# Experts taken in an order sorted by their tokens, and part of the gate/up transfers moved ahead of the down transfers

### What does this kernel compute?

```
logits = h @ r_w + r_b                      # (320, 32)
top_v, top_i = top_k(logits, 4)
combine = softmax weights of the 4, else 0
for e in range(32):
    gu = h @ w_gu[e] + b_gu[e]              # w_gu[e]: 1024 x 2048
    gate = min(gu[:, :1024], 7);  up = clip(gu[:, 1024:], -7, 7)
    act = (up + 1) * (gate * sigmoid(1.702 * gate))
    out += combine[:, e] * (act @ w_dn[e] + b_dn[e])    # w_dn[e]: 1024 x 1024
```

### What was edited?

Routing also sorts the experts by their number of tokens. The place in the sequence of each rank is a constant: experts 0 and 1 keep the first two places (their key is made the smallest), then the ranks 4, 31, 5, 30, ... alternate from the light and the heavy end, and the ranks 3 and 2 come last. Comparisons of the keys, two more groups of small matmuls and a running sum turn that into `itemtab` by place, with the expert at each place behind it. SyncE reads the expert's number from the table. The memset of the accumulator moves behind the routing on VectorE. SyncE's order of transfers per place changes too: three gate/up slabs of the next place, the four down slabs of the place before it, then the other five gate/up slabs.

```diff
+    put("tie", np.where(e < 2, e - 1000.0, e / 64.0)[None, :])
+    rank_at = np.array([0, 1] + [4 + i // 2 if i % 2 == 0 else E - 1 - i // 2 for i in range(E - 4)] + [3, 2])
...
+NLEAD = 3
...
-            def expert(e, odd, last1, last2):
-
-                for s in range(IT_SLOTS):
-                    wait_read(s, last2 if s < NAHEAD else last1)
+            def loads(e, slots, odd, last):
+
+                for s in slots:
+                    wait_read(s, last)
                     load(e, s, odd)
+
+            def step_on(place, odd):
+                last = last_item(place - 2)
+                e = expert_at(place)
+                loads(e, range(0, NLEAD), odd, last)
+                loads(expert_at(place - 1), range(DC, IT_SLOTS), odd, last)
+                loads(e, range(NLEAD, DC), odd, last)
+
+            def expert_at(place):
+                at = slice(place + E + 1, place + E + 2) if isinstance(place, int) else ds(place + (E + 1), 1)
+                return sp.value_load(itemtab[0:1, at], min_val=0, max_val=E - 1)
...
-            last0 = last_item(0)
-            for s in range(NAHEAD, IT_SLOTS):
-                wait_read(s, last0)
-                load(1, s, True)
             with sp.Fori(1, E // 2) as pairs:
-                e = pairs * 2
-                expert(e, False, last_item(e - 1), last_item(e - 2))
-                expert(e + 1, True, last_item(e), last_item(e - 1))
+                step_on(pairs * 2, False)
+                step_on(pairs * 2 + 1, True)
+            loads(expert_at(E - 1), range(DC, IT_SLOTS), True, last_item(E - 2))
...
             for s in range(3):
-                last = mm(b[0:E, 0:1], sel[:, s, :], ones[:, 0:1], start=(s == 0), stop=(s == 2))
+                mm(b[0:E, 0:2], sel[:, s, :], ones[:, 0:2], start=(s == 0), stop=False)
+            mm(b[0:E, 1:2], C("tie", 1), ones[0:1, 0:1], start=False, stop=False)
+            for s in range(3):
+                mm(b[0:E, 2:2 + E], ones[:, 0:E], sel[:, s, :], start=False, stop=False)
+            mm(b[0:E, 2:2 + E], ones[0:1, 0:E], C("tie", 1), start=False, stop=True).then_inc(turn_filled, 1)
+            pe.wait_ge(keys_compared, 1)
+            b = open_turn("order")
+            mm(b[0:E, 0:1], smaller[0:E, 0, :], ones[0:E, 0:1], start=True, stop=True)
+            for g in range(3):
+                last = mm(b[0:E, 1 + g * E:1 + (g + 1) * E], ones[0:E, 0:E], smaller[0:E, 0, :], start=True, stop=True)
             last.then_inc(turn_filled, 1)
...
-            nc.vector.memset(yacc[:, :, :], 0.0).then_inc(summed, 1)
+            wait_filled(dve, "order")
+            b = bank_of("order")
+            step(TS(at_place[0:E, 0, :], C("rank_at", E), b[0:E, 0:1], None, ALU.is_equal))
+            TS(place_of[0:E, 0, :], b[0:E, 1:97], C("rank_at_col", E), None, ALU.is_equal).then_inc(taken["v"], 1)
+            nc.vector.tensor_tensor_scan(places_upto[0:E, 0, 1:E + 1], ones[0:E, 0:E], at_place[0:E, 0, :], 0.0,
+                                         ALU.mult, ALU.add).then_inc(places_ready, 1)
...
+            nc.vector.memset(yacc[:, :, :], 0.0).then_inc(summed, 1)
```

More of the change, by code:

```diff
@@ L85, in _constants @@
     put("e_col", e[:, None])
-    put("before96", (e[:, None] < np.arange(96)[None, :] % E))
-    put("upto96", (e[:, None] <= np.arange(96)[None, :] % E))
+    put("tie", np.where(e < 2, e - 1000.0, e / 64.0)[None, :])
+    rank_at = np.array([0, 1] + [4 + i // 2 if i % 2 == 0 else E - 1 - i // 2 for i in range(E - 4)] + [3, 2])
+    put("rank_at", np.tile(rank_at, (E, 1)))
+    put("rank_at_col", rank_at[:, None])
     put("first96", (np.arange(96) % E == 0)[:, None])
@@ L144, in _turns @@
     out += [(n, o, bank) for (n, o), bank in zip(owned(routing), (7, 0, 4, 5, 6, 7, 1, 2, 3, 0, 1, 2, 3, 0))]
-    out += list(zip(("count", "place", "posT", "xitems", "xpos", "xcomb"), "vvvvvv", (4, 5, 6, 7, 4, 5)))
+    out += list(zip(("count", "order", "place", "posT", "xitems", "xpos", "xcomb"), "vvvvvvv", (4, 7, 5, 6, 7, 4, 5)))
     return out
@@ L200, in build @@
         ones = sb("ones", [P, P])
-        itemtab = sb("itemtab", [1, E + 1], I32)
+        itemtab = sb("itemtab", [1, 2 * E + 1], I32)
         lbt = sb("lbt", [P, 3, H])
@@ L311, in build @@
         nitems, bounds = rtake(1, 1), rtake(2, 1)
+        smaller, at_place, places_upto = rtake(E, 1), rtake(E, 1), rtake(E + 1, 1)
+        place_of = rtake(96, 1)
         assert roff[0] <= 3 * T
@@ L353, in build @@
         sel_routed, nitems_ready, ohi_ready = sem("sel_routed"), sem("nitems_ready"), sem("ohi_ready")
+        keys_compared, places_ready = sem("keys_compared"), sem("places_ready")
         rexp_wanted, rexp_ready = sem("rexp_wanted"), sem("rexp_ready")
@@ L981, in _ @@
             pe.wait_ge(nitems_ready, 1)
+            pe.wait_ge(places_ready, 1)
             b = open_turn("place")
[L983 to L986, removed]
+            mm(b[0:E, 0:1], places_upto[0:E, 0, 0:E], nitems[0:E, 0, :], start=True, stop=True)
+            mm(b[0:E, 1:2], places_upto[0:E, 0, 1:E + 1], nitems[0:E, 0, :], start=True, stop=True)
+            mm(b[0:1, 2:3 + E], nitems[0:E, 0, :], places_upto[0:E, 0, :], start=True, stop=True)
+            mm(b[0:1, 3 + E:3 + 2 * E], C("e_col", E), at_place[0:E, 0, :], start=True, stop=True).then_inc(turn_filled, 1)
             flip_gathered(0)
@@ L998, in _ @@
             b = open_turn("xitems")
-            mm(b[:, 0:X], startrep[0:E, 0, :], OHI[0:E, :], start=True, stop=True).then_inc(turn_filled, 1)
-            wait_taken(pe, TURN["posT"])
+            mm(b[0:96, X:2 * X], place_of[0:E, 0, :], ohi_from[0:E, :], start=True, stop=True)
+            mm(b[:, 0:X], startrep[0:E, 0, :], ohi_from[0:E, :], start=True, stop=True).then_inc(turn_filled, 1)
+            wait_taken(pe, TURN["xitems"])
             b = open_turn("xpos")
@@ L1612, in _ @@
             TS(bsel[0:96, :], ones[0:96, 0:CAP], C("first96", 96), None, ALU.mult).then_inc(bsel_ready, 1)
+            nc.vector.memset(places_upto[0:E, 0, 0:1], 0.0)
             wait_filled(dve, "count")
-            TS(over[0:E, 0, :], C("thr", E), bank_of("count")[0:E, 0:1], None, ALU.is_lt).then_inc(taken["v"], 1)
+            b = bank_of("count")
+            TS(smaller[0:E, 0, :], b[0:E, 2:2 + E], b[0:E, 1:2], None, ALU.is_gt).then_inc(keys_compared, 1)
+            TS(over[0:E, 0, :], C("thr", E), b[0:E, 0:1], None, ALU.is_lt).then_inc(taken["v"], 1)
             dve.wait_ge(taken["v"], taken_count(TURN["count"]))
             nc.vector.tensor_reduce(nitems[0:E, 0, :], over[0:E, 0, :], AX, ALU.add).then_inc(nitems_ready, 1)
-            nc.vector.memset(yacc[:, :, :], 0.0).then_inc(summed, 1)
+            wait_filled(dve, "order")
[4 more added lines that the diff above has]
+                                         ALU.mult, ALU.add).then_inc(places_ready, 1)
             wait_filled(dve, "place")
             b = bank_of("place")
-            TS(itemtab[0:1, 0:E + 1], b[0:1, 2:3 + E], 1.0, None, ALU.mult)
-            TS(bounds[0:96, 0, :], b[0:96, 0:2], 1.0, None, ALU.mult).then_inc(taken["v"], 1)
+            TS(itemtab[0:1, 0:2 * E + 1], b[0:1, 2:3 + 2 * E], 1.0, None, ALU.mult)
+            TS(bounds[0:E, 0, :], b[0:E, 0:2], 1.0, None, ALU.mult).then_inc(taken["v"], 1)
             dve.wait_ge(taken["v"], taken_count(TURN["place"]))
             TT(startrep[0:E, 0, :], bounds[0:E, 0, 0:1].broadcast_to([E, P]), ones[0:E, :], ALU.mult)
-            step(TS(ohi_from[0:96, :], C("item_no", 96), bounds[0:96, 0, 0:1], None, ALU.is_ge))
-            STT(OHI[0:96, :], C("item_no", 96), bounds[0:96, 0, 1:2], ohi_from[0:96, :], ALU.is_lt, ALU.mult)\
+            step(TS(ohi_from[0:E, :], C("item_no", E), bounds[0:E, 0, 0:1], None, ALU.is_ge))
+            STT(ohi_from[0:E, :], C("item_no", E), bounds[0:E, 0, 1:2], ohi_from[0:E, :], ALU.is_lt, ALU.mult)\
                 .then_inc(ohi_ready, 1)
@@ L1633, in _ @@
             wait_filled(dve, "xitems")
+            TS(OHI[0:96, :], bank_of("xitems")[0:96, X:2 * X], 1.0, None, ALU.mult)
             STT(frow[:, 0, :], bank_of("xitems")[:, 0:X], 1.0, C("item_no"), ALU.mult, ALU.subtract).then_inc(taken["v"], 1)
```

### Where does the old version spend its time?

How to read it: one execution, slowest core, us unless ns; L and a number is a source line. 1 busy time by engine, 2 the same in 40 slices (tenths; PEclk the granted TensorE clock), 3 DMA queues, 4 the chain that set the end, 5 groups by cost and what they waited for, 6 DMA issues and landing times.

```text
span 1464.4 us, 29353 instructions
## 1 busy us (share of the span) xinstructions
PE 1318.3 (90%) x11946; PEld 601.5 (41%) x11947; DVE 509.4 (35%) x1166; ACT 278.1 (19%) x527; POOL 22.8 (2%) x38
## 2 busy tenths in 40 slices
PE   4999999999989998978797999897999879799996
PEld 1656576666653332323132334232343323233342
DVE  3143225223373332323133334232343323144345
ACT  2130013000031221212011222121222111122222
POOL 0000000000000000000000000000000000000000
PEclk8999989879988999989798999998999989899997
DMA  9777341305266999999999999999699999999740
GB/s 389 310 307 305 100 175 62 117 17 187 86 262 238 414 414 415 415 418 419 418 416 417 418 419 418 416 418 418 279 399 409 413 417 418 419 418 392 286 173 36
DMA packets 87457, 471.07 MB, mean 322 GB/s; under 512 B 7984, under 2 KB 8000, under 8 KB 51360
## 3 DMA queue, kind: packets, MB, share of 16 engines
q1 hardware_dynamic: 84416, 460.68, 77.4%
q0 software_dynamic: 2432, 7.75, 1.9%
q10 hardware_dynamic: 576, 2.14, 0.4%
HBM read 465.69 MB, written 4.85 MB: 321 GB/s over the span
## 4 chain that ended last, share of the span: by engine, by line
PE 72%; DMA 16%; SPq 6%; DVE 2%; issue 2%; ACT 1%; DVEq 0%; ACTq 0%
PE bank L948 21%; DMA ring<-in_exp_w_dn 13%; PE bank L645 12%; PE bank L965 12%; SPq L467 6%; PE bank L917 4%; PE bank L903 4%; PE bank L784 2%; PE bank L643 2%; PE bank L827 2%; PE bank L924 2%; DMA arena<-in_exp_w_gu 2%; DMA ring<-in_ada_w 2%; ACT arena L1220 1%; PE bank L957 1%
## 5 line engine op out<-in xcount | busy, mean ns | idle before, releaser
L948 PE MATMUL bank<-arena 128*32 128x512 f32 x1984 | 251.2, 644 | 45.1 <-DMA arena<-in_exp_w_gu 45.0
L965 PE MATMUL bank<-ring,arena 128*32 128x256 f32 x3584 | 219.5, 382 | 32.8 <-ACT arena L1220 18.1
L1671 DVE TENSOR_SCALAR arena<-bank 128x256 f32<-128x256 f32 x56 | 23.8, 425 | 567.9 <-PE bank L948 567.9
L948 PE MATMUL bank<-ring,arena 128*32 128x512 f32 x1600 | 193.3, 628 | 16.7 <-DMA ring<-in_exp_w_gu 16.7
L1665 DVE TENSOR_TENSOR gates<-gates,bank 128x1280 f32<-128x1280 f32 x112 | 166.6, 1488 | 92.1 <-PE bank L917 92.1
L645 PE MATMUL bank<-arena,ring 128*128 128x320 f32 (+1 forms) x592 | 179.3, 464 | 2.0 <-DVE arena L1295 2.0
L965 PEld LDWEIGHTS bank<-ring,arena 128*32 128x32 f32 x3584 | 105.2, 109 | 131.4 <-issue 49.7
L948 PEld LDWEIGHTS bank<-arena 128*32 128x32 f32 x1984 | 56.5, 113 | 215.3 <-DMA arena<-in_exp_w_gu 107.8
L645 PEld LDWEIGHTS bank<-arena,ring 128*128 128x128 f32 (+1 forms) x592 | 118.2, 203 | 64.1 <-issue 24.1
L1217 ACT ACTIVATE arena<-arena 128x256 f32<-128x256 f32 x56 | 23.4, 417 | 458.4 <-DVE arena L1671 458.4
L948 PEld LDWEIGHTS bank<-ring,arena 128*32 128x32 f32 x1600 | 48.3, 112 | 142.3 <-issue 97.7
(11 more groups left out here) (268 smaller groups left out, 915.4 us busy)
## 6 DMA issues: line engine op xcount, KB each, us to landing
ring<-in_exp_w_gu SPq DMA_DIRECT2D x128, 1024.0 KB, 20.3
ring<-in_exp_w_dn SPq DMA_DIRECT2D x128, 1024.0 KB, 11.0
arena<-in_exp_w_gu SPq DMA_DIRECT2D x128, 1024.0 KB, 19.5
ring<-in_ada_w SPq DMA_DIRECT2D x24, 1024.0 KB, 20.8
ring<-in_w_in SPq DMA_DIRECT2D x20, 1024.0 KB, 10.2
ring<-in_w_out SPq DMA_DIRECT2D x4, 1024.0 KB, 7.2
ring<-in_w_in SPq DMA_DIRECT2D x4, 528.0 KB, 10.7
arena<-in_state_hgrn POOLq DMA_DIRECT2D x4, 512.0 KB, 8.2
```

The source lines that it names most:

```text
L948: last = mm(out[part(g), :, :], h2g[:, chunk(k)], w[:, :, columns(g)], start=False, stop=(k == DC - 1), tile_position=(0, CAP * g))
L965: last = mm(banks[2][part(g), HALF:2 * HALF], actT[:, chunk(k)], pair(item_slot(DC + k // 2))[:, k % 2, columns(g)], start=(k == 0), stop= ...
```

### What were the times without the change?

| | before |
|---|---|
| time, median of 3 runs | 1466.72 us (1464.06 to 1467.15) |
| profiled execution, its time and its span | 1466.42 us, 1464.4 us |
| TensorE matmul busy | 1318.3 us, 90% of the span |
| items (matmul groups, line 1671's count) | 56 |
| expert weight transfers | 3 x 128 of 1024 KB |
| HBM read | 465.69 MB |
| TensorE waits for gate/up transfers, odd and even experts | 45.0 us and 16.7 us |
| TensorE waits for down transfers | 14.6 us |

### Did it help?

New time over old: 0.9768, so faster.

The changed kernel takes 1431.92 us (median of 4 runs, 1429.3 to 1435.05) against 1466.54 us for the kernel before in the same comparison: a ratio of 0.9768, with a 95% interval of 0.9741 to 0.9795. That is 34.6 us faster.

The account below looks back on a forecast made before the run. Weight transfers bind most of the expert stage: unstalled end 1373 us, minus 7.5 (lead), plus about 3 (routing), 1369 us; 25 us stalls and 22 to 25 us closing give 1417 us span, 1420 us time, range 1402 to 1442.

Parts of the forecast that it names:

- transfers bind for most of the stage and that their idle time can be won: Expert stage: 963 us of weight transfers against 856 us of TensorE; some 26 us idle around 1040, 1320 and 1360 us.
- 25 us of stalls: Expert stage: allowance for transfers stalling at two- and three-item experts, which take TensorE 30.6 and 45.9 us; 25 us.
- the lead fills 7.5 us: First expert's end: the queue stands until 460.4 us waiting for down slots; three gate/up transfers can fill 7.5 us.
- About 3 us for the longer routing chain: Routing ahead of the experts: the longer chain adds about 3 us, less what the moved memset gives back.
- A closing stretch of 22 to 25 us: End of the kernel: only the last expert's last down matmuls and the closing norm follow, 22 to 25 us.
- The way to slower that I named: Expert stage: lead delays down transfers, TensorE holds up the queue, 2 us at each of 30 experts; 1475 us, slower 0.06.

### Why was the prediction right, and where its sum was off?

I forecast 1420 us, 1402 to 1442, faster; the kernel took 1431.92 us, a ratio of 0.9768 (0.9741 to 0.9795). The direction was right, and so was the mechanism, that transfers set the time once no backlog of TensorE is left behind them. The time lies 12 us above the likeliest value, and the sum was nearer than its terms: the stalls were set 18 us too low, and the start and the closing stretch together some 11 us too high.

**The main cause is the order of the experts; the lead adds to it only in that order.** An expert takes 30.1 us of transfers, and TensorE takes 15.3 us per item of up to 32 tokens; the two had been waiting for each other in turn. Counted from the experts' first gate/up matmul to the last scaling of the output, the stage fell from 1011.9 to 978.9 us, by 33.0 us. Taking the experts by number again, with the lead kept (three gate/up transfers of the next expert issued ahead of the down transfers), gave all of it back (1011.8 us; ratio 1.0019). The new order without the lead kept 21.9 us of it, and the lead on top brought 11.1 us. Which order it is matters as well. Exchanging only one pair of places in the order by number, so that a one-item expert came last, gained 14.8 us, close to one item of TensorE. Sorting from heavy to light with the lead, which also ends light but does not take turns, gained 13.3 us; taking turns on top of the light end gained another 19.6 us. In turn but with a three-item expert last, 11.5 us were left.

**That transfers bind for most of the stage and that their idle time can be won: held, but for less than forecast.** Before, they ran at 317, 338 and 315 GB/s around 1040, 1320 and 1360 us; after, at 402 to 417 GB/s there. Part of the holes only moved to 480 to 720 us, where the three-item experts now stand. The last transfer landed 965.6 us after the first gate/up matmul, against 976.2 us before: 10.6 of the 33.0 us. The larger part, 22.4 us, came behind it: until the last scaling 13.4 us were left, against 35.7 us before, where TensorE was still working off the last expert's two items. The forecast had it the other way round, with the transfers ending 29 us sooner (at 1394 us, 1369 plus 25, against 1423 us) and some 18 us won behind them.

**25 us of stalls: the mis-sized term.** Transfers lacked 37.3 us beside the three three-item experts (480 to 720 us, 348 to 356 GB/s against 418) and 5.8 us in the run of two-item experts from 1040 to 1400 us, 43.1 us in all. I had seen that three items, 45.9 us, exceed an expert's 30.1 us of transfer, but had allowed only 25 us for all stalls, as if the light neighbours absorbed most of it. They didn't: the gate/up transfers two places on wait until the heavy expert's last item has read its slabs, so with one expert of buffering about 12 us of transfer time were lost per heavy expert. Taking turns lowers that only from 15.9 us per heavy expert (47.8 us for three in one block) to 12.4. With one of the three moved to the very end, where nothing is left to transfer, the last transfer landed 11.2 us sooner, but TensorE's backlog behind it cost more.

**That the lead fills 7.5 us in which the queue of transfers stood at the first expert's end: held.** At the start it gave 6.6 us. With the lead taken away and the order kept, the stage took 11.1 us more, 2.2 us of it beside the heavy experts. In the order by number the same lead gave nothing (0.1 us): there TensorE's backlog at the end set the time, and transfers that came earlier only waited longer, at 297 and 258 GB/s where the kernel before had 338 and 315. What the lead is worth thus hangs on the order.

**About 3 us for the longer routing chain: too much, and hidden.** From the copy of the token ranks on VectorE to the first gate/up slab matmul it took 15.7 us against 13.9 us before, 1.8 us more, with the 2.2 us memset moved out of its way. The experts still began 3.3 us earlier in the profiled execution (443.49 against 446.80 us), because the unchanged part ahead was shorter that time; that was luck.

**A closing stretch of 22 to 25 us: it was 18.7 us,** counted from the landing of the last down transfer at 1409.1 us to the end of the span. With the measured stalls and the real start the sum nearly comes out: 1369 us for transfers that never stall (from 460.4 us on 364 of 2.51 us each, less 7.5 us for the lead, plus 3 us for routing), plus 43.1, less 6.3 for the start (3 us allowed for routing, 3.3 us earlier in fact), plus 18.7, is 1424.5 us of span against 1427.8.

**The way to slower that I named did not come.** I feared that the lead would hold up the down transfers, for 1475 us. (That figure does not follow from its terms: 2 us at each of 30 experts on top of the sum's 1417 us is 1477 us before any lost tail is counted.) TensorE's waits for down transfers did rise from 14.6 to 57.4 us, but its waits for gate/up transfers fell from 61.7 to 15.4 us, 72.8 us in all against 76.3. Without the lead the two were 13.3 and 52.5 us, 65.8 in all, in a stage 11.1 us longer. So the lead moves waits from one kind of transfer to the other, and their total doesn't tell which kernel is faster.

What stays open: 0.7 of the 17.3 us by which taking turns brought the last landing forward, 1.3 of the lead's 10.1 us there, and 3.3 us of the sum are not tied to a stretch.

### What carries over to other kernels?

When two resources take turns as the bottleneck, add up each one's total first (here 963 us of transfers, 32 experts at 30.1 us, and 856 us of TensorE, 56 items at 15.3 us), then order the work so that the one with the larger total never stands: mix heavy and light pieces within the reach of the buffers, and end on a light piece, so that little of the other resource's work is left after the last transfer; here that end was worth more than the holes in between. Expect a stall for each piece that outgrows the buffers as long as transfers are still to come behind it. An earlier transfer is worth its time only if transfers set the end: test it in the order in which it will run.

### What did the runs show of the hardware?

A queue of 1 MiB transfers, issued back to back, held 417 to 418 GB/s from 720 to 1040 us in the changed kernel, and up to 420 GB/s in the run from heavy to light, on this one core. The Trainium skill, "DMA: Bandwidth & Descriptors", section "Where 436 GB/s comes from", gives 435 GB/s as the ceiling of the ports into SBUF; the trace lies at 96% of that.

With the experts from heavy to light, TensorE's granted clock fell to 0.76 to 0.84 between 1280 and 1400 us, where it was busy for 25 to 29 of 40 us. These are means over both levels: shorter windows there show 0.50 (1.2 GHz) and 1.00 (2.4 GHz). The transfers still moved 415 to 420 GB/s, so where TensorE was the one that waited the lower clock did not hold them up. It cost time only on the very last item, after whose transfers nothing was left to wait for: 24 matmuls of the gather took 2.56 us there, at 0.50, against 1.29 us at 1.00.

The part of the kernel ahead of the experts' routing is the same in all seven kernels, and yet the copy of the token ranks on VectorE, which ends it, began between 427.6 and 432.9 us from one profiled execution to another. The two earliest had a mean granted clock of 0.935 over the first 400 us, the two latest 0.9125. A difference of a few microseconds between two profiles is safer read from a common instruction than from the span's start.
